# Expert-up product on 208 columns instead of 224, 16 tokens' hidden values by gathered rows, one routing pair moved

**Profiler page.** How to read it: one execution, slowest core, us unless ns; L and a number is a source line. 1 busy time by engine, 2 the same in 40 slices (tenths; PEclk the granted TensorE clock), 3 DMA queues, 4 the chain that set the end, 5 groups by cost and what they waited for, 6 DMA issues and landing times.

```text
span 3484.6 us, 55509 instructions
## 1 busy us (share of the span) xinstructions
PE 3456.3 (99%) x19232; PEld 3151.7 (90%) x19232; DVE 2617.5 (75%) x4216; ACT 1883.1 (54%) x2880; POOL 1122.5 (32%) x621
## 2 busy tenths in 40 slices
PE   9999999999999999999999999999999999999998
PEld 8888999999998888888888889999999988888887
DVE  6766678888657888788787666878786578778887
ACT  5674566565554444444556745565655544444443
POOL 1000037888850111111010000378888411111110
PEclk9999999999999999999999999999999999999999
DMA  8765578888889999999667554888889899999994
GB/s 308 249 228 195 204 248 242 242 232 253 246 272 361 349 357 357 350 356 352 222 238 254 194 199 188 267 242 245 227 260 242 286 355 352 350 358 357 349 345 169
DMA packets 330535, 966.96 MB, mean 277 GB/s; under 512 B 117920, under 2 KB 217888, under 8 KB 229408
## 3 DMA queue, kind: packets, MB, share of 16 engines
q1 hardware_dynamic: 210592, 801.60, 65.8%
q0 software_dynamic: 82944, 134.48, 12.8%
q10 hardware_dynamic: 36864, 29.38, 2.6%
HBM read 897.72 MB, written 65.50 MB: 276 GB/s over the span
## 4 chain that ended last, share of the span: by engine, by line
PE 87%; DVE 6%; ACT 3%; issue 2%; DMA 1%; POOL 0%; SPq 0%; DVEq 0%; ACTq 0%
PE bank L579 24%; PE bank L582 14%; PE bank L832 10%; PE bank L834 10%; PE bank L833 10%; PE bank L595 5%; PE bank L597 5%; PE bank L596 5%; ACT hi L903 2%; DVE arena L1861 2%; DVE arena L1867 2%; PE bank L623 1%; PE bank L636 1%; DMA gelu_scratch<-gelu_out 1%; DMA raw<-w_in 1%
## 5 line engine op out<-in xcount | busy, mean ns | idle before, releaser
L1337 DVE TENSOR_TENSOR lo<-raw,hi 128x1024 fp32r<-128x1024 f32 x1284 | 1572.8, 1229 | 640.3 <-ACT hi L903 634.6
L903 ACT ACTIVATE hi<-raw 128x1024 fp32r<-128x1024 f32 x1284 | 1350.5, 1055 | 1230.3 <-PE bank L834 688.3
L579 PE MATMUL bank<-xhl,hi 128*128 128x448 f32 (+1 forms) x4480 | 982.0, 357 | 1.9 <-DVE gelu_out L1679 1.9
L579 PEld LDWEIGHTS bank<-xhl,hi 128*128 128x128 f32 x4480 | 794.6, 190 | 3.0 <-DVE gelu_out L1679 1.5
L832 PE MATMUL bank<-hi,xhl 128*128 128x512 f32 x2016 | 770.0, 382 | 5.9 <-DVE xhl L1885 1.3
L834 PE MATMUL bank<-hi,xhl 128*128 128x512 f32 x2016 | 764.7, 379 | 0.0
L833 PE MATMUL bank<-lo,xhl 128*128 128x512 f32 x2016 | 764.7, 379 | 0.0
L1270 POOL DMA_INDIRECT gates_scratch<-sel,slots x256 | 510.1, 1993 | 646.0 <-issue 624.0
L582 PEld LDWEIGHTS bank<-xhl,lo 128*128 128x128 f32 x4480 | 609.6, 191 | 10.2
L582 PE MATMUL bank<-xhl,lo 128*128 128x224 f32 (+1 forms) x4480 | 606.8, 273 | 0.0
L832 PEld LDWEIGHTS bank<-hi,xhl 128*128 128x128 f32 x2016 | 381.6, 189 | 78.3 <-DVE xhl L1885 23.9
(11 more groups left out here) (194 smaller groups left out, 2489.5 us busy)
## 6 DMA issues: line engine op xcount, KB each, us to landing
raw<-u_t SPq DMA_DIRECT2D x256, 1024.0 KB, 5.5
raw<-v_t SPq DMA_DIRECT2D x256, 1024.0 KB, 6.6
raw<-w_in SPq DMA_DIRECT2D x76, 1024.0 KB, 6.6
gates_scratch<-arena SPq DMA_DIRECT2D x32, 1024.0 KB, 8.6
raw<-w_out SPq DMA_DIRECT2D x32, 1024.0 KB, 4.9
raw<-wq SPq DMA_DIRECT2D x32, 1024.0 KB, 4.9
gelu_scratch<-gelu_out ACTq DMA_DIRECT2D x256, 112.0 KB
scr<-gelu_scratch SPq DMA_DIRECT2D x256, 112.0 KB, 6.0
```

Of the source, the lines that this page charges most:

```text
L579: pe.matmul(acc[:, 0:2 * width], w, xhl[:, c, :, 0:width].rearrange("p a (b t) -> p a t b", b=NB), start=(c == 0), stop=False)
L903: act.activation(to[:], half, ACT.Copy).then_inc(hi_done, 1)
L1337: dve.tensor_tensor(wide_lo[v][:], half, wide_hi[v][:].bitcast(F32), ALU.subtract).then_inc(lo_done, 1)
```

**Starting point.**

| what | value |
| --- | --- |
| time, median of 3 | 3487.7 us |
| profiled execution: its time, its span | 3486.86 us, 3484.6 us |
| TensorE busy | 3456.3 us (99%) |
| VectorE busy | 2617.5 us (75%) |
| ScalarE busy | 1883.1 us (54%) |
| GpSimd busy | 1122.5 us (32%) |
| expert-up stage of layer 0 | about 442 to 1064 us |
| one dot of gathered rows on VectorE, 128x2048 | 2284 ns, 64 of them |
| time in which TensorE waited for something named | under 3 us at any one line |

**Reference program.**

```
q = einsum('bld,dk->blk', x, wq)                      # 8 heads, 2 halves of 128
s = einsum('blhpc,hpnc->blhpn', q, sub_keys)          # key scores
s1, i1 = top_k(s[..., 0, :], 16); s2, i2 = top_k(s[..., 1, :], 16)
top_s, pos = top_k(s1[..., :, None] + s2[..., None, :], 16)
eidx = the chosen pairs i1 * 128 + i2;  g = softmax(top_s)
h = einsum('td,tkd->tk', x, u[eidx])                  # expert up
a = g * gelu(h)
y = einsum('tk,tkd->td', a, v[eidx])                  # expert down
```

**Patch.** Of the 224 dense tokens 16 (numbers 208 to 223, "tabled") leave the expert-up product but stay in the expert-down product. Their hidden values come from gathered rows of `u`: 16 gathers and 16 dots a layer, in the expert-up stage (8 groups of 16 partitions). The gelu of each dot times its gate weight is added to the gate table in place of the gate weight, and the gelu tile loaded for them is set to 1.0. The 32 tokens at the end are treated as before, and their dots in the `v_t` stream move to even steps. The first routing pair moves into the query projection, with its key scores. The last part of the first layer norm (two products a piece) moves from VectorE to GpSimd. The trip through DRAM has 2 stores and 24 loads for two heads of the second block, instead of 4 and 8. GpSimd's order of scatters and gathers is new.

```diff
+N_TABLED = 16
+T_VALUE = L - N_GATHERED
+T_DENSE = T_VALUE - N_TABLED
+QUARTERS, EIGHTHS = P // N_GATHERED, P // N_TABLED
+DENSE_GROUPS = (T_DENSE - P) // N_TABLED
+N_DOTS, N_DOTS_B = NSEL // QUARTERS, NSEL // EIGHTHS
+B_PER_PAIR = 2 * PK // EIGHTHS
...
-    begin = 0 if n == 0 else 2 * BODY + (n - 1) * 3 * BODY
-    return [begin + (t if n == 0 else 3 * t // 2) for t in range(2 * BODY)]
+    return [(n - 1) * 26 + 13 * t // 8 for t in range(2 * BODY)]
+EARLY_KEYS_AT = 5
+ROUTE_AHEAD_AT = 19
-DOT_IN_V_AT = {18 * k // 5: k for k in range(2 * N_DOTS)}
+DOT_IN_U_AT = {at: s for s, at in enumerate((60, 63, 66, 78, 118, 121, 124, 136, 176, 179, 182, 194, 210, 213, 216, 223))}
+TABLED_AT = {at + 2: hp for at, s in DOT_IN_U_AT.items() for hp in range(PH // 2) if s == B_PER_PAIR * (hp + 1) - 1}
+DOT_IN_V_AT = {2 * ((18 * k + 5) // 10): N_DOTS_B + k for k in range(2 * N_DOTS)}
...
@@ sync @@
-                        sp.wait_ge(bounced[hp], 16 * 4 * (layer + 1))
-                        for src, dst in ((slots_dram[layer], slots_q), (weights_dram[layer], weights_q)):
+                        sp.wait_ge(bounced[hp], 16 * 2 * (layer + 1))
+                        for src, by_e, by_q in ((slots_dram[layer], slots_e, slots_q), (weights_dram[layer], weights_e, weights_q)):
+                            listed = src[hp, 0:T_VALUE - P].rearrange("(g t) (e k) -> e t g k", t=N_TABLED, e=EIGHTHS)
+                            for e in range(EIGHTHS):
+                                sp.dma_start(by_e[e * N_TABLED:(e + 1) * N_TABLED, hp], listed[e]).then_inc(repacked[hp], 16)
...
@@ tensor, query projection @@
+                        if g == 2:
+                            pe.wait_ge(early_stored, NB * (layer + 1))
...
+                            if g == 1 and kc == EARLY_KEYS_AT:
+                                pe.wait_ge(keys_in, 16 * (layer + 1))
+                                pe.wait_ge(q_summed, 4)
+                                for b in range(NB):
+                                    key_scores(b, 0).then_inc(early_keyed, 1)
...
@@ scalar @@
+                    def gelu_tabled(hp):
+                        four = dots_b[:, B_PER_PAIR * hp:B_PER_PAIR * (hp + 1)]
+                        act.wait_ge(dotted, layer * ALL_DOTS + B_PER_PAIR * (hp + 1))
+                        act.activation(four, four, ACT.Gelu).then_inc(b_gelu, 1)
...
@@ gpsimd @@
+                    def scatter_tabled(h):
...
+                        for k in range(h % 2 * B_PER_PAIR // 2, (h % 2 + 1) * B_PER_PAIR // 2):
+                            add_one(2, slots_e[:, hp, DENSE_GROUPS, k:k + 1], dots_b[:, hp * B_PER_PAIR + k:hp * B_PER_PAIR + k + 1])
...
+                    for n in range(N_PIECES + 1):
+                        if n < N_PIECES:
+                            part, cols = piece(n)
+                            pool.tensor_tensor(part, part, ln_gb[:, 0, cols], ALU.mult).then_inc(x_weighted, 1)
...
                     scatter_first(0)
                     scatter_first(1)
                     scatter_second(0)
+                    scatter_second(1)
+                    pool.wait_ge(x_rows_b_in, 16 * EIGHTHS * (layer + 1))
+                    gathers(0, 1, 2)
                     scatter_first(2)
+                    gather(3)
                     scatter_first(3)
                     scatter_second(2)
+                    scatter_tabled(0)
+                    scatter_second(3)
+                    scatter_tabled(1)
+                    gathers(4, 5, 6)
...
                     scatter_first(7)
+                    gathers(12, 13, 14)
                     scatter_second(6)
+                    scatter_tabled(4)
+                    gather(15)
                     scatter_second(7)
+                    scatter_tabled(5)
+                    scatter_tabled(6)
+                    scatter_tabled(7)
...
@@ vector @@
+                    for m in range(BODY, N_WQ):
+                        split_lo(AT_WQ, m // BODY, m % BODY)
...
+                        if m >= ROUTE_AHEAD_AT:
+                            route_ahead(m - ROUTE_AHEAD_AT)
...
+                        if at in DOT_IN_U_AT:
+                            if DOT_IN_U_AT[at] == 0:
+                                dve.wait_ge(x_rows_b_in, 16 * EIGHTHS * (layer + 1))
+                            dot(DOT_IN_U_AT[at])
+                        if at - 2 in TABLED_AT:
+                            weigh_tabled(TABLED_AT[at - 2])
```

More of the change, by code:

```diff
@@ L182, in build @@
     u_rows, v_rows = (u_rows_0, u_rows_1), (v_rows_0, v_rows_1)
[L183 to L184 removed]
+    slots_dram = [nc.dram_tensor(f"slots_scratch{i}", [PH // 2, P, 2 * PK], U32, kind="Internal").ap() for i in range(DEPTH)]
+    weights_dram = [nc.dram_tensor(f"weights_scratch{i}", [PH // 2, P, 2 * PK], F32, kind="Internal").ap() for i in range(DEPTH)]
     with ExitStack() as ctx:
@@ L303, in build @@
         N_SCATTER = 16 * PK
[L304 to L308, removed]
+        N_SCATTER_E = 16 * DENSE_GROUPS * (PK // EIGHTHS)
+        N_SCATTER_B = 16 * (PK // EIGHTHS)
+        N_REPACK = 16 * 2 * (QUARTERS + EIGHTHS)
+        gelu_in = [scr[:, 2048 + i * L:2048 + i * L + T_VALUE] for i in range(4)]
+        gate_in = [scr[:, 3072 + i * L:3072 + i * L + T_VALUE] for i in range(4)]
+        prod = [scr[:, i * L:i * L + T_VALUE] for i in range(2)]
         bank = [ctx.enter_context(nc.psum_tensor(f"bank{i}", [P, W], F32)) for i in range(8)]
@@ L359, in build @@
         gate_arg, gate_exp, routed = both("gate_arg"), both("gate_exp"), both("routed")
-        scattered = [both(f"scattered{b}") for b in range(NB)]
+        scattered = [both(f"scattered{b}") for b in range(NB + 1)]
+        x_rows_b_in, b_gelu, b_weighted = both("x_rows_b_in"), both("b_gelu"), both("b_weighted")
         crossed, summed, gelu_done = both("crossed"), both("summed"), both("gelu_done")
@@ L482, in bounce @@
                         sp.wait_ge(routed, pairs_before + NB * (hp + 1))
[L483 to L487, removed]
@@ L489, in repack @@
-                    def repack(hp):
-                        sp.wait_ge(bounced[hp], 16 * 4 * (layer + 1))
-                        for src, dst in ((slots_dram[layer], slots_q), (weights_dram[layer], weights_q)):
+                        pair = slice(hp * GROUP, (hp + 1) * GROUP)
+                        for src, dst in ((slots[:, NB - 1, pair], slots_dram[layer]), (sel[:, 0, NB - 1, pair], weights_dram[layer])):
+                            sp.dma_start(dst[hp], src).then_inc(bounced[hp], 16)
@@ L779, in _, with key_scores @@
                             turn_block(1, 3)
+                    def key_scores(b, k):
+                        for j in range(4):
+                            last = pe.matmul(bank[4 * b + k if k else b][:, j * P:(j + 1) * P], q_t[:, 4 * k + j, b * P:(b + 1) * P],
+                                             keys_sb[:, 4 * k + j, :], start=True, stop=True)
+                        return last
                     for g in range(1, D // W):
@@ L793, in _ @@
                                 turn_query(kc)
-                    pe.wait_ge(keys_in, 16 * (layer + 1))
+                            if g == 1 and kc == EARLY_KEYS_AT:
[3 more added lines that the diff above has]
+                                    key_scores(b, 0).then_inc(early_keyed, 1)
                     for b in range(NB):
-                        for k in range(4):
+                        for k in range(1, 4):
                             pe.wait_ge(q_summed, max(12, 4 * k + 4) if b == 0 else 16)
[L800 to L803, removed]
+                            key_scores(b, k).then_inc(keyed, 1)
                     def hidden(i, j, first=False):
@@ L1137, in _ @@
                             store_q_group(m // BODY - 1)
+                        if m == ROUTE_AHEAD_AT - 1:
+                            act.wait_ge(turn_lo, 3 * (DC // 2))
+                            for b in range(NB):
+                                act.wait_ge(early_keyed, NB * layer + b + 1)
+                                store_key_scores(b, 0).then_inc(early_stored, 1)
                     for j in range(NSPLIT - 1):
                         split_hi(AT_U, 0, j)
+                        if j == 1:
+                            gate_exps(0)
                     store_q_group(3)
                     split_hi(AT_U, 0, NSPLIT - 1)
[L1142 to L1145, removed]
+                    for b in range(NB):
+                        for k in range(1, 4):
+                            act.wait_ge(keyed, 3 * b + k)
+                            store_key_scores(b, k).then_inc(keys_stored, 1)
                     def take_cross(i, m, rounds, first=False):
@@ L1233, in _ @@
                         if j == 4:
-                            act.wait_ge(dotted, (layer + 1) * 2 * N_DOTS)
+                            act.wait_ge(dotted, (layer + 1) * ALL_DOTS)
                             act.activation(y_hi[:], y_sum, ACT.Copy).then_inc(y_hi_done, 1)
@@ L1283, in scatter_second @@
```

(144 more changed lines are left out.)

122 lines of the change are left out of this document (70 added, 52 removed).

**After the run.** The kernel now needs 1.1% less time.

The changed kernel takes 3449.1 us (3447.6 to 3450.8, 4 runs) against 3487.5 us (3484.4 to 3488.1, 4 runs) in the same comparison: ratio 0.9891, 95% interval 0.9876 to 0.9907. That is 38.4 us less, where 48 us were forecast.

The account below looks back on a forecast made before the run. The prediction took TensorE, busy all the time where the change acts, as the bound, if VectorE, GpSimd and DMA keep pace. 3487.7 us less 54 for narrower matmuls plus 6 in charges gave 3440 us, range 3429 to 3464.

Parts of the forecast that it names:

- The matmuls: Expert-up product: wide matmul loses 13 ns for 32 columns, narrow one nothing; 0.106 us a half, 54 us less in all.
- The charge for the new work: Expert-up stage: GpSimd's last gather and its dot come late, mostly hidden by splits four halves (9 us) ahead; 5 us charged.
- The expert-down product keeps its width and gains nothing: Expert-down stage: the product's width is unchanged, so no gain was forecast there.
- The early key scores: Query projection: key scores of the first routing pair moved there; 1 us charged.
- The strongest way to the other side: Expert-up stage: DMA engines near 1.0, u_t loads late, 30 us a layer longer, ending at 3500 us; chance of slower 0.04.

**Why the prediction held, and which of its steps did not.**

The time came out inside the range (3440 us forecast, 3429 to 3464 us the range, 3449 us measured), by two misses that partly cancel, and that is luck: the changed kernel with its dots at the old steps, which lacks the second of them, takes 3467.7 us, outside the range. What made the kernel faster is the narrower expert-up product, as forecast: with that product cut to 208 columns and nothing put in its place (the hidden values of 16 tokens left out), the kernel before takes 3435.9 us, 50.4 us less. The change gave back 30 us of it in the expert-up stages and won 16 us in the expert-down stages that nobody had asked it for.

**The matmuls: right, 54 us forecast and 50.4 us measured.** The prediction took the wide matmul at 13 ns less for 32 columns fewer and the narrow one at nothing, since 256 and 224 columns both cost 110 ns. Measured are 11 ns (191 to 180) and 2 ns (110 to 108), and a half went from 2.41 to 2.30 us as predicted. The Trainium skill, "TensorE: Matmul & The Clock Gate", section "Back-to-back issue gap", gives N / 2.4 + 2.5 ns at full clock as the gap of a matmul taken by itself and says that in a stream of weight loads and matmuls both set the spacing. By the formula an estimate is 176 ns for 416 columns, near the 180 ns of the trace, and 89 ns for 208 columns, where the trace has 108 ns. The 19 ns more would agree with the sentence on the weight loads, but no run here changes the weight loads (190 ns long, overlapped) to show that they are the reason.

**The charge for the new work: this step failed, 5 us forecast and 30 us measured.** The prediction looked at GpSimd: its last gather (forecast about 490 us after the stage's start) might come late, VectorE would wait for the rows, and the splits' lead of four halves (9 us) would hide it. The last gather of layer 0 came 509 us after the start, but that wait never came: no wait of VectorE for gathered rows is in the trace, and the last gather itself had waited 10.2 us for a dot to free its buffer. The path that mattered is another. A gelu tile exists twice. It may be filled again only when its store to DRAM has landed, two tiles later. Two tiles are 9.2 us at 2.30 us a half, and the store is issued 3.7 us after the filling (572.88 to 576.60 us for one), which leaves 5.5 us for the landing. By the semaphore updates in the trace half of the 256 stores land within 4.6 us. The 23 stores that had three gathers near them (issued between 10 us before the store and its landing) have a median of 9.3 us; with the new gathers cut to 64 bytes a row (and the dots short) the 23 stores with three gathers near them have a median of 5.1 us. Three late stores in the chain of waits of the changed kernel (start us, length us, what), behind the bursts that start at 704.17, 918.53 and 1003.69 us:

```profile
710.68 9.44 DMA gelu_scratch<-gelu_out
...
921.15 11.05 DMA gelu_scratch<-gelu_out
...
1007.74 10.68 DMA gelu_scratch<-gelu_out
```

ScalarE waits for that landing ahead of its next splits, and VectorE's cross add, which frees the PSUM bank for TensorE, comes behind ScalarE's part. The chain of waits of the changed kernel just after the first burst of three gathers shows it (start us, length us, what):

```profile
581.20 9.50 DMA gelu_scratch<-gelu_out
590.91 0.11 issue
591.02 1.06 ACT hi L943
592.10 0.98 DVE lo L1445
...
594.46 0.60 DVE arena L1887
595.17 2.23 DVE arena L1990
597.41 0.29 DVE gelu_out L1787
```

Issued at 581.20, the store takes 9.5 us; the splits behind it bunch up; a routing step (L1887) and a dot of 2.2 us (L1990) then stand in front of the add. TensorE waited 0.34 us at 591.58 and 1.32 us at 597.75. The gathers lengthen the stores, and the dots make the add, the gelu and with it the store start late (ScalarE waited 37.1 us for the add, 4.5 us with short dots): both press on the same two tiles. With the new dots cut to 16 columns the kernel takes 3434.6 us, with the gathers cut as well 3418.6 us, and with dots and gathers whole but four gelu tiles 3419.2 us. That last run decides it: the dots and the 1 MB gathers are nearly free, and without the limit of two tiles all but a few of the 30 us are gone. How the dots' half of the loss passes from one tile to the next was not followed further. The Trainium skill, "DMA: Bandwidth & Descriptors", section "Issuing engines are not separate DMA queues", says that DMAs started by ScalarE, SyncE or GpSimd run on the same 16 engines and interleave; ScalarE's waits for its own stores, 130 us with GpSimd's gathers cut and 227 us with them whole (short dots both times), agree with it.

The rows could have told it. In the kernel before ScalarE already waited 105.7 us for these stores, 52 times and up to 5.7 us at once, and the first three gathers for the end tokens, from 1019.25 us on, already made one late (start us, length us, engine, line):

```profile
1022.33 1.00 POOL L1264 DMA_INDIRECT arena<-u_rows,rows_q  x1 [0.30 <-issue]
...
1023.61 0.34 ACTq L1160 DMA_DIRECT2D gelu_scratch<-gelu_out  x1
...
1033.74 0.36 ACT L1153 ACTIVATE gelu_out<-bank 128x224 f32<-128x224 f32 x1 [5.34 <-DMA gelu_scratch<-gelu_out]
```

That it cost TensorE next to nothing then was slack, and the change took the slack: a shorter half, more on the DMA engines, more on VectorE.

**"The expert-down product keeps its width and gains nothing": failed, it gained 16 us.** The prediction had no term in its sum for the dots of the expert-down stage, which the change moved to even steps. In the kernel before a dot often fell into an odd step. VectorE then worked through it before the product and the low part that TensorE's next tile begins with, and the weight load waited, 0.5 us at a time. The timeline of the kernel before (start us, length us, engine, line):

```profile
1313.95 2.28 DVE L1861 CUSTOM_DVE_ANT_0 arena<-arena 128x2048 f32<-128x2048 f32 x1
1316.16 0.08 DVE L1861 DVE_READ_ACCUMULATOR2_ANT dots<- 128x1 f32 x1
1316.16 0.38 DVE L1881 TENSOR_TENSOR scr<-scr 128x224 f32<-128x224 f32 x1
1316.46 0.38 DVE L1885 TENSOR_TENSOR xhl<-scr,xhl 128x224 fp32r<-128x224 f32 x1
...
1316.90 0.19 PEld L832 LDWEIGHTS bank<-hi,xhl 128*128 128x128 f32 x1 [0.50 <-DVE xhl L1885]
```

At an even step the dot stands behind the product and the low part, and the split of the odd step lies between it and the next product. In the kernel before with the even steps alone no such wait of the weight loads is left in the window from 1100 to 1700 us, where the kernel before had 23 of them, 11.4 us together:

```profile
1325.39 2.28 DVE L1861 CUSTOM_DVE_ANT_0 arena<-arena 128x2048 f32<-128x2048 f32 x1
1327.60 0.08 DVE L1861 DVE_READ_ACCUMULATOR2_ANT dots<- 128x1 f32 x1
1327.60 1.22 DVE L1337 TENSOR_TENSOR lo<-raw,hi 128x1024 fp32r<-128x1024 f32 x1
1328.74 0.39 DVE L1881 TENSOR_TENSOR scr<-scr 128x224 f32<-128x224 f32 x1
1329.04 0.39 DVE L1885 TENSOR_TENSOR xhl<-scr,xhl 128x224 fp32r<-128x224 f32 x1
```

That kernel takes 3470.9 us, 16.1 us less than the kernel before, and the changed kernel with the old steps takes 3467.7 us, 18.6 us more. The waits were to be seen ahead of the result, but only in the rows of the weight loads (23.9 us in 48 waits at L832): the matmul rows of the same line show 1.3 us. The figure of under 3 us that stands in the table of the kernel before for TensorE's waits at any one line holds for the matmul rows alone.

**The early key scores, moved into the query projection: about right.** 1 us was charged; the expert-up stage of layer 0 begins 2.0 us later than before (447.73 against 445.77 us).

**The strongest way to the other side** was that the DMA engines near their limit would make the loads of `u_t` late, 30 us a layer. The engines were busy 0.90 of the time between 440 and 1050 us, 0.86 before. Loads of `u_t` made ScalarE wait 26 us over both layers, 12 us before, and with four gelu tiles 30 us in a kernel 30 us faster. So the DMA traffic did press, but through a small store with a short deadline, hardly through the large loads.

The sum as the runs have it: 3487.5 us, less 50 for the columns, less 16 to 19 for the even steps, plus 30 for dots and gathers behind two gelu tiles, gives 3449 to 3452 us; measured were 3449.1 us.

**What to carry to other kernels.**

When a stage is shortened or filled, take each ring of buffers in it and set its turn against the whole trip it must cover: here two tiles gave 9.2 us, the tile was stored 3.7 us after it was filled, and 5.5 us were left for a store that lands in 4.6 us in the median, but in 9.3 us beside a burst of three 1 MB gathers. The slow landings decide, not the median. An engine's waits that cost the bottleneck nothing today (105.7 us on those stores in the kernel before) are the first place to look for what the next change will cost. And a long filler operation belongs right behind the operation that the bottleneck waits for, not in front of it: the same dots at other steps were worth 16 us in the expert-down stages.

**What the runs showed of the hardware.**

- Below 256 columns the narrow matmul, with a weight load of its own each time, hardly feels its columns: 110 ns apart at 256 and at 224 columns, 108 ns at 208. The wide one goes from 218 ns at 512 to 191 ns at 448 and 180 ns at 416.
- After a burst of three 1 MB gathers a store of 104 KB landed late: a median of 9.3 us over 23 stores, against 4.6 us over all 256; with the new gathers cut to 8 KB each the 23 stores with three gathers near them had 5.1 us.
- One of TensorE's waits cost more than its length. After 1.89 us of idle time ahead of 933.09 us the granted clock fell below full, and the next eight wide matmuls took 2.27 us instead of 1.67 us. The two halves from 933.09 us on took 6.33 us instead of 4.60 us. The windows of the changed kernel around it:

```profile
925.00:930.00 5.00, 5.00 (x37) 5.00 (x36) 0.00 (x0) 0.00 (x0) 1.00 1.01 415
930.00:935.00 5.00, 3.11 (x18) 2.91 (x18) 0.38 (x1) 0.34 (x1) 0.90 1.01 420
935.00:940.00 5.00, 5.00 (x30) 4.98 (x29) 0.38 (x1) 0.34 (x1) 0.76 1.16 328
940.00:950.00 10.00, 10.00 (x70) 10.00 (x69) 0.75 (x2) 0.91 (x3) 1.00 1.02 303
```

  They are those of the accumulating tiles alone (TensorE's matmuls and weight loads, then VectorE and ScalarE); the last three columns are clock, DMA share and GB/s. A mean of 0.90 and then 0.76 between the levels of 2.4 and 1.2 GHz means that the lower one held for about 1.0 and 2.4 us of the two stretches (0.10 and 0.24 of the clock missing, times two, times 5 us). The length of the wait alone does not tell it: after the longest wait of the same kernel, 2.13 us ahead of 2456.77 us, the clock stayed at 1.00 and the next eight wide matmuls took 1.67 us. The changed kernel with the old steps of the dots shows such a stretch once, after a wait of 1.88 us ahead of 2653.56 us: eight wide matmuls took 2.81 us.
- Cutting 32 gathers of 1 MB to 8 KB (dots cut too) changed GpSimd's pace little: between 860 and 950 us it carried out 40 instructions in the changed kernel and 45 with short ones, and 41 in the kernel before. The DMA traffic in the same window was 283 GB/s with whole gathers and 251 GB/s with short ones.
